# A hybrid decoder step: the two helper engines' work of a scan pair in another order, conv rows in another PSUM bank, the mixing between the last tiles, the first rows split first

**Profile.** The page is one execution under the profiler, slowest core; times in us unless marked ns, Lnnn a source line. Parts: engine busy times, 40 slices in busy tenths (PEclk is TensorE's granted clock), DMA queues, the critical chain, the costliest instruction groups (busy, mean ns, idle before and its releaser), DMA issues.

```text
span 1634.1 us, 21958 instructions
## 1 busy us (share of the span) xinstructions
PE 1492.4 (91%) x8487; PEld 877.9 (54%) x8488; DVE 609.4 (37%) x1335; ACT 372.9 (23%) x626; POOL 206.2 (13%) x303
## 2 busy tenths in 40 slices
PE   5999898989999999999999998997899899999986
PEld 4988777878799964443443443443244334434432
DVE  4785676675574414221221221311231212212213
ACT  4554545454353315100100100100011001001002
POOL 4022232323275000000000000000000000000000
PEclk9998988899899999999999999998999999999998
DMA  6532433434354473999999999999699999999994
GB/s 211 155 110 82 125 117 107 135 107 135 100 153 154 155 275 142 429 427 428 429 428 428 428 429 430 427 428 421 277 428 429 430 428 428 429 429 430 428 427 183
DMA packets 123471, 495.85 MB, mean 303 GB/s; under 512 B 7205, under 2 KB 95325, under 8 KB 98009
## 3 DMA queue, kind: packets, MB, share of 16 engines
q1 hardware_dynamic: 85216, 471.74, 71.0%
q10 hardware_dynamic: 35888, 18.88, 4.0%
q0 software_dynamic: 2304, 4.40, 0.9%
HBM read 483.65 MB, written 11.34 MB: 303 GB/s over the span
## 4 chain that ended last, share of the span: by engine, by line
PE 57%; DMA 27%; DVE 7%; issue 5%; ACT 2%; SPq 1%; POOL 1%; ACTq 0%; DVEq 0%; POOLq 0%
DMA ring_b<-in_w_gu 26%; PE bank L1306 16%; PE bank L1359 9%; PE bank L1145 6%; PE bank L827 3%; PE bank L836 3%; PE bank L1259 3%; PE bank L1056 2%; PE bank L1067 2%; PE bank L832 2%; PE bank L1160 2%; PE bank L829 2%; PE bank L808 1%; DVE arena L2131 1%; DMA ring<-in_w_in 1%
## 5 line engine op out<-in xcount | busy, mean ns | idle before, releaser
L1306 PE MATMUL bank<-ring_b,xe 128*64 128x512 f32 x1280 | 353.3, 618 | 43.2 <-DMA ring_b<-in_w_gu 43.2
L1306 PEld LDWEIGHTS bank<-ring_b,xe 128*64 128x64 f32 x1280 | 116.7, 142 | 264.1 <-issue 263.7
L1306 PE MATMUL bank<-ring,xe 128*64 128x512 f32 x768 | 226.0, 594 | 5.7 <-DMA ring<-in_w_gu 5.5
L1359 PE MATMUL bank<-ring,actT 128*64 128x512 f32 x768 | 228.8, 598 | 0.0
L1479 ACT ACTIVATE swi<-swi 128x256 f32<-128x256 f32 x66 | 27.4, 417 | 569.3 <-DVE swi L2352 569.3
L2352 DVE TENSOR_SCALAR swi<-bank 128x256 f32<-128x256 f32 x64 | 27.2, 425 | 340.2 <-PE bank L1306 335.1
L1145 PE MATMUL bank<-rounded,ring_r 128*128 128x320 f32 x912 | 134.3, 308 | 1.9 <-DVE ring_r L2179 1.9
L1145 PEld LDWEIGHTS bank<-rounded,ring_r 128*128 128x128 f32 x912 | 133.2, 188 | 3.1 <-DVE ring_r L2179 2.9
L782 POOL TENSOR_TENSOR kept<-take 128x256 bf16<-128x256 bf16 x15 | 9.2, 613 | 875.7 <-PE bank L1341 875.7
L1359 PE MATMUL bank<-ring_b,actT 128*64 128x512 f32 x256 | 114.5, 601 | 4.3 <-ACT actT L1831 4.3
L1306 PEld LDWEIGHTS bank<-ring,xe 128*64 128x64 f32 x768 | 75.0, 137 | 77.1 <-issue 77.1
(11 more groups left out here) (353 smaller groups left out, 2070.2 us busy)
## 6 DMA issues: line engine op xcount, KB each, us to landing
ring_b<-in_w_gu SPq DMA_DIRECT2D x83, 2048.0 KB, 17.1
ring<-in_w_down SPq DMA_DIRECT2D x50, 2048.0 KB, 18.8
ring<-in_w_gu SPq DMA_DIRECT2D x49, 2048.0 KB, 16.8
ring<-in_w_in SPq DMA_DIRECT2D x32, 1024.0 KB, 5.4
ring_b<-in_w_down SPq DMA_DIRECT2D x16, 2048.0 KB, 14.7
arena<-in_state_ssm ACTq DMA_DIRECT2D x16, 512.0 KB, 5.0
out<-arena ACTq DMA_DIRECT2D x16, 512.0 KB, 3.6
ring<-in_w_branch_ssd SPq DMA_DIRECT2D x8, 1024.0 KB, 5.3
```

The source lines that it names most:

```text
L1306: mm = pe.matmul(bank[q][side(h), :], xe[:, j, side(h)], moe_slot(2 * i + h)[:, 2 * FF * k + 512 * q:2 * FF * k + 512 * q + 512], start=Fa ...
L1359: mm = pe.matmul(bank[4 + half][side(h), :], actT[:, f, side(h)], w[:, D * k + 512 * half:D * k + 512 * half + 512], start=False, stop=(f ...
```

**Starting point.**

| what | before |
| --- | --- |
| time, median of 3 runs | 1639.19 us (1637.15 to 1639.44) |
| the profiled execution | 1635.9 us, its span 1634.1 us |
| TensorE matmuls busy | 1492.4 us (91% of the span) |
| VectorE busy | 609.4 us (37%) |
| ScalarE busy | 372.9 us (23%) |
| TensorE idle between 164 and 490 us | 24 us, of which 24.1 us behind a wait |
| DMA between 654 and 1634 us | 412 GB/s, engines 0.97 busy |
| granted TensorE clock, 164 to 490 us, by stretch | 0.79 to 1.00 |

**Task.**

```python
def hybrid_layer(x, conv_prefix, ssm_init, ...):
    hn = rmsnorm(x, norm_mix)
    proj = hn @ w_in
    z, xbc, dt_raw, uv, gates = jnp.split(proj, [SPLIT_Z, SPLIT_XBC, SPLIT_DT, SPLIT_UV], axis=-1)
    xpad = jnp.concatenate([conv_prefix.astype(xbc.dtype), xbc], axis=1)
    new_conv = xpad[:, -(CONV_W - 1):]
    conv = conv_b
    for k in range(CONV_W):
        conv = conv + xpad[:, k:k + l] * conv_w[k]
    xbc_act = jax.nn.silu(conv)
    xs, b_ssm, c_ssm = jnp.split(xbc_act, [D_INNER, D_INNER + SSD_GROUPS * D_STATE], axis=-1)
    ...
    dt = jax.nn.softplus(dt_raw.astype(jnp.float32) + dt_bias.astype(jnp.float32))
    y_ssd, new_ssm = ssd_chunked(xs, dt, a_log, ..., ssm_init)
    ...
    y_ssd = rmsnorm(y_ssd * jax.nn.silu(z), gnorm_w)
    u, v = jnp.split(jax.nn.gelu(uv, approximate=False), 2, axis=-1)
    v = layernorm(v, v_norm_w, v_norm_b)
    y_mlp = chunk_gmlp(u, v, w_spatial, b_spatial)
    g_ssd, g_mlp = jnp.split(jax.nn.sigmoid(gates), 2, axis=-1)
    merged = g_ssd * (y_ssd @ w_branch_ssd) + g_mlp * (y_mlp @ w_branch_mlp)
    h = x + merged @ w_out
    hf = rmsnorm(h, norm_ffn)
    return h + moe_ffn(hf, ...), new_conv, new_ssm, v
```

**Patch.** At the start, ScalarE and VectorE split the first weight tile, then the rows of the normalised input, then two more weight tiles; the transposed rows go round six banks in place of four. The layer norm's statistics are taken in two halves, and the transposes of the per-head time factors move from behind the fourth conv tile to the seventh v tile. The mixing of the gMLP branch, which stood behind the last conv tile, is placed between the last two conv tiles and behind them. In the scan, ScalarE reads the last tile of the pair before, copies the first state half, and exponentiates after VectorE has made the segments; the second state half and the chunk states are copied ahead of the conv rows, the stores, the silu and the remaining splits. The conv rows use bank 3, which `heads` also uses, behind the transposes of the next pair's x. VectorE takes the gated output ahead of the tile of the pair before, and its splits later. The core of the diff:

```diff
@@ -474,6 +474,7 @@
         MIX_BANKS = (5, 6, 3, 7)
+        ROWS_BANK = 3
         BRANCH = ([("mlp", 0), ("w", 2)] + [("y", i) for i in range(4)]
...
@@ -853,10 +854,10 @@
             for k in range(KD):
-                if k >= 4:
-                    pe.wait_ge(S["hnT_ready"], k - 3)
+                if k >= 6:
+                    pe.wait_ge(S["hnT_ready"], k - 5)
                 for c in range(3):
-                    mm = turn(bank[(2, 3, 6, 7)[k % 4]][:, tok(c)], hn[0:rows(c), c, k * P:k * P + P])
+                    mm = turn(bank[2 + k % 6][:, tok(c)], hn[0:rows(c), c, k * P:k * P + P])
                 mm.then_inc(S["hnT_psum"], 1)
...
@@ -887,21 +888,19 @@
                 turn_v(m - 1)
+                if m == 6:
+                    pe.wait_ge(S["dt_w"], 1)
+                    for kind, src in enumerate((0, None, 3, 4)):
+                        for c in range(3 if kind < 3 else 1):
+                            v = acumT[0:H, tok(c)] if src is None else dtmp[0:H, src, tok(c)]
+                            mm = turn(bank[4][0:rows(c), kind * 96 + c * H:kind * 96 + c * H + H], v)
+                    mm.then_inc(S["tm_psum"], 1)
             project("z", 0)
...
                 project("conv", n)
-
-            pe.wait_ge(S["dt_w"], 1)
-            for kind, src in enumerate((0, None, 3, 4)):
-                for c in range(3 if kind < 3 else 1):
-                    v = acumT[0:H, tok(c)] if src is None else dtmp[0:H, src, tok(c)]
-                    mm = turn(bank[4][0:rows(c), kind * 96 + c * H:kind * 96 + c * H + H], v)
-            mm.then_inc(S["tm_psum"], 1)
-            project("conv", 4)
-            project("conv", 5)
...
@@ -918,19 +917,25 @@
                 for i in range(count):
-                    mm = turn(bank[2][0:STATE_ROWS, i * P:i * P + P], pack[:, first + i, :])
+                    mm = turn(bank[ROWS_BANK if g else 2][0:STATE_ROWS, i * P:i * P + P], pack[:, first + i, :])
                 mm.then_inc(S["cs_psum"], 1)
...
             pe.wait_ge(S["ws_ready"], 2)
+            pe.wait_ge(S["v_ready"], 3)
+            mix(0)
+            mix(1)
+            project("conv", 4)
+            mix(2)
+            mix(3)
+            project("conv", 5)
             last_rows(0, 0)
-            pe.wait_ge(S["v_ready"], 3)
-            for g in range(4):
-                mix(g)
+            mix(4)
+            mix(5)
             pe.wait_ge(S["cs_ready"], 1)
             last_rows(0, 1)
-            for g in range(4, GH):
-                mix(g)
+            mix(6)
+            mix(7)
...
@@ -943,7 +948,7 @@
                     else:
-                        pe.wait_ge(S["seg_ready"], PAIRS)
+                        pe.wait_ge(S["e_ready"], PAIRS)
                     for k in range(KD):
...
@@ -994,7 +999,10 @@
                 if j:
-                    pe.wait_ge(S["seg_ready"], j)
+                    pe.wait_ge(S["e_ready"], j)
+                    jj, after_g = (j - 1) % 4, (j - 1) // 4 + 1
+                    if jj >= 2 and after_g < G:
+                        pe.wait_ge(S["cs_ready"], 2 * after_g + jj - 1)
                 else:
...
@@ -1082,17 +1090,15 @@
                     open_group(j // 4)
-                elif jj >= 2 and after_g < G:
-                    pe.wait_ge(S["xw_ready"], j + 1)
-                    last_rows(after_g, jj - 2)
                 if three:
...
                 if j + 1 < PAIRS:
-                    if jj >= 2 and after_g < G:
-                        pe.wait_ge(S["cs_ready"], 2 * after_g + jj - 1)
                     turn_x(j + 1)
+                if jj >= 2 and after_g < G:
+                    pe.wait_ge(S["e_ready"], j + 1)
+                    last_rows(after_g, jj - 2)
                 beside_half(j, 1 + k)
...
@@ -1499,11 +1505,12 @@
             act.wait_ge(S["ident_ready"], 1)
-            for q in range(3):
-                split_tile(q)
+            split_tile(0)
             for k in range(KD):
                 act.wait_ge(S["hnT_psum"], k + 1)
-                act.copy(hn_hi[:, k, :], bank[(2, 3, 6, 7)[k % 4]][:, 0:T]).then_inc(S["hn_hi_ready"], 1)
+                act.copy(hn_hi[:, k, :], bank[2 + k % 6][:, 0:T]).then_inc(S["hn_hi_ready"], 1)
+            for q in range(1, 3):
+                split_tile(q)
...
@@ -1582,11 +1589,12 @@
                 act.wait_ge(S["cs_psum"], 2 * g + part + 1)
+                b = bank[ROWS_BANK if g else 2][0:STATE_ROWS]
                 if part == 0:
-                    act.copy(csout[32 * g:32 * g + STATE_ROWS, 0:512], bank[2][0:STATE_ROWS, :]
+                    act.copy(csout[32 * g:32 * g + STATE_ROWS, 0:512], b[:, :]
                              ).then_inc(S["cs_ready"], 1)
                 else:
-                    act.copy(csout[32 * g:32 * g + STATE_ROWS, 512:768], bank[2][0:STATE_ROWS, 0:2 * P]
+                    act.copy(csout[32 * g:32 * g + STATE_ROWS, 512:768], b[:, 0:2 * P]
                              ).then_inc(S["cs_ready"], 1)
...
@@ -1612,7 +1620,7 @@
-                act.wait_ge(S["head_psum"], j + 1)
+                act.wait_ge(S["seg_ready"], j + 1)
                 if j >= 2:
...
@@ -1678,6 +1686,9 @@
                     read_u(n)
+            def split_after(tile):
+
+                kind, n = tile
                 if kind != "gs":
...
@@ -1701,34 +1712,37 @@
-            late = []
+            convolved = []
             for j in range(PAIRS):
                 jj, after_g = j % 4, j // 4 + 1
-                tiles = beside(j)
+                tiles, late = beside(j), beside(j - 1)[-1] if j else None
+                if j:
+                    read_beside(late)
+                    convolved += [n for kind, n in (late,) if kind == "conv"]
+                read_state(j, 0)
                 read_heads(j)
-                read_state(j, 0)
                 exponent(j)
...
                     read_b(j // 4)
-                elif jj >= 2 and after_g < G:
+                read_state(j, 1)
+                read_chunk_states(j)
+                if jj >= 2 and after_g < G:
                     read_rows(after_g, jj - 2)
                 if j:
-                    store_states(j - 1)
-                for n in late:
-                    silu(n)
-                late = []
+                    split_after(late)
                 if len(tiles) == 3:
                     read_beside(tiles[0])
-                    late += [n for kind, n in tiles[0:1] if kind == "conv"]
-                read_state(j, 1)
-                read_chunk_states(j)
-                for tile in tiles[-2:]:
-                    if tile == tiles[-1]:
-                        for n in late:
-                            silu(n)
-                        late = []
-                    read_beside(tile)
-                    late += [n for kind, n in (tile,) if kind == "conv"]
+                if j:
+                    store_states(j - 1)
+                for n in convolved:
+                    silu(n)
+                if len(tiles) == 3:
+                    split_after(tiles[0])
+                read_beside(tiles[-2])
+                split_after(tiles[-2])
+                if len(tiles) == 3 and tiles[0][0] == "conv":
+                    silu(tiles[0][1])
+                convolved = [n for kind, n in tiles[len(tiles) - 2:-1] if kind == "conv"]
             act.wait_ge(S["decay_ready"], PAIRS)
...
@@ -1923,12 +1937,13 @@
+            split_tile(0)
             for k in range(KD):
-                if k in (0, 2, 5):
-                    split_tile((0, 2, 5).index(k))
                 dve.wait_ge(S["hn_hi_ready"], k + 1)
-                dve.tensor_tensor(hn_lo[:, k, :], bank[(2, 3, 6, 7)[k % 4]][:, 0:T], hn_hi[:, k, :].bitcast(F32),
+                dve.tensor_tensor(hn_lo[:, k, :], bank[2 + k % 6][:, 0:T], hn_hi[:, k, :].bitcast(F32),
                                   ALU.subtract).then_inc(S["hnT_ready"], 1)
+            for q in range(1, 3):
+                split_tile(q)
...
@@ -1999,17 +2014,36 @@
                               ).then_inc(S["dt_w"], 1)
+            stats = ysum[:, 0:36].rearrange("p (c n) -> p c n", c=3)
+
+            def half_stats(half):
+
+                for c in range(3):
+                    r = rows(c)
+                    i = dve.bn_stats(stats[0:r, c, 6 * half:6 * half + 6], vtok[0:r, c, hb(c, half)])
+                link(i)
+
             for m in range(3, 8):
...
                 split_tile(m + 5)
+                if m == 3:
+                    dve.wait_ge(S["vt_ready"], 4)
+                    half_stats(0)
+                if m == 5:
+                    link(dve.memset(tm[:, :, :], 0.0))
+                    dve.wait_ge(S["tm_psum"], 1)
+                    dve.tensor_copy(tm[:, 0:3, 0:2 * H],
+                                    bank[4][:, 0:288].rearrange("p (a b) -> p a b", a=3)[:, :, 0:2 * H])
+                    dve.tensor_copy(tm[0:NS, 0:3, 2 * H:3 * H],
+                                    bank[4][0:NS, 0:288].rearrange("p (a b) -> p a b", a=3)[:, :, 2 * H:3 * H])
```

(40 more changed lines are left out.)

**After the run.** The edit saved 3.5% of the run time.

The changed kernel takes 1581.03 us (median of four executions, 1577.8 to 1581.75) against 1638.17 us for the kernel before in the same comparison: a ratio of 0.965, 95% interval 0.963 to 0.967, so 57 us less. The forecast was 1620 us, with 1606 to 1634 us as its range.

The account below looks back on a forecast made before the run. TensorE was taken to bound the kernel to about 570 us, expert weights from about 654 us; about 19 us saved, less 3 us new waits, plus 3 us clock, gives 19 us: 1620 us, range 1606 to 1634 us.

Parts of the forecast that it names:

- waits of TensorE on ScalarE in the scan: In the scan, TensorE waits for ScalarE's state and conv-row copies; 15 of 18.1 us taken as removed.
- the start and the mixing: Before the scan: most of the mixing's 2.2 us and of the first normalised rows' 2.0 us stall saved.
- a faster clock: TensorE's granted clock, called the unsure term, may rise with fewer gaps; 3 us of gain counted.
- new waits: States are stored and loaded later in a pair; 3 us allowed for new waits there and on VectorE.
- a denser TensorE may be held lower: Caveat to the clock gain: TensorE with fewer gaps may get a lower granted clock; no size given.
- The path: TensorE's time saved before the merge comes off the end nearly whole; nothing later changes.
- the main wait: In the scan, `new_state` waits 9.7 us in all for ScalarE's copy of the second state half.
- The 5.6 us behind the conv rows: In the scan, transposes wait 3.1 + 2.5 us for ScalarE to empty bank 2; moving rows to bank 3 removes it.
- The fear of late state loads: Late state loads cost some 14 pairs 2 us each, 28 us against 19 gained, near 1648 us; slower 0.09.

**Why the prediction had the direction and a third of the size.**

The forecast was 19 us of gain, 1620 us; 57 us were measured. It had counted 15 us for waits of TensorE on ScalarE in the scan, 4 us for the start and the mixing, 3 us for a faster clock, less 3 us for new waits.

The main cause of the outcome is the new order of the helper engines' work in the scan. TensorE hardly waits there any more, and for that reason its clock stays at the higher level nearly throughout: of the 51.8 us by which the scan became shorter, 21.1 us are waits that are gone and 30.7 us are the same matmuls taking less time. With this order alone, and everything ahead of the scan as before, the kernel took 1585.0 us, against 1633.9 us for the kernel before beside it.

The term that was mis-sized is the clock. The prediction said "I count 3 us of gain" and allowed that a denser TensorE may be held lower. It was about 30 us: in the scan TensorE's busy time for the same matmuls fell from 295.8 to 265.0 us, while the granted clock rose from 0.89 to 0.98 of its higher level of 2.4 GHz. The figure that the prediction itself gave for the clock, 0.87 between 245 and 286 us, already means about 5 us in those 41 us alone (an estimate, 0.13 x 41 us), so 3 us for the whole scan did not follow from it. That the gaps caused the low clock was shown by filling them: the kernel before, with useless matmuls put where TensorE waited in each pair, ran its scan at 0.98, was busy for the same 265.0 us without the added work, and took 1615.2 us against 1633.9 us beside it. The Trainium skill, on the page "TensorE: Matmul & The Clock Gate", section "A second HAM failure mode: psum-queue depth-cycling", tells of a kernel in which short idle times between groups of matmuls, coming often enough, made the clock swing between its two levels; the traces here agree, with 0.89 where 22.4 us of idle time lay scattered over the scan and 0.98 where 1.4 us were left.

The path was right, and so was the main wait: time saved before the merge did come off the end nearly whole (55.8 us up to the end of the scan, 54 us of the span), and TensorE had waited for ScalarE's copies of the states, which stood behind work that nobody waits for. With the copies of the second state half, the chunk states and the conv rows alone put back behind the stores, the silus and the splits, TensorE waited 12.8 us for the state copy again (in the slowest execution, the one profiled), and the kernel took 1604.5 to 1624.6 us in three of four executions and 1631.1 us in the fourth, against 1581.0 us. By the three, that is 24 to 44 of the 57 us; what the earlier copy of the first state half and the later exponentials gave was not tried apart. The waits were sized fairly well: 15 us were counted, and 19.0 us of waits for ScalarE's copies went, which is all of them in the scan. The 3 us allowed for new waits were not needed: the other waits fell too, from 3.4 to 1.4 us.

One reason given for the waits was wrong. The 5.6 us behind the conv rows were to go because the rows got another bank. With the rows back in bank 2 and at their old place, but ScalarE in its new order, the scan took 266.4 us, as with bank 3, and the kernel 1577.5 us. In the kernel before ScalarE came late to those rows: in the pair looked at, its copy began 2.0 us after their transposes ended, behind a wait of 1.02 us for VectorE's segments; in the kernel with bank 2 and the new order the copy was done before the transposes of x were due. Which of the reordered steps made it timely (the segments, which no longer wait for ScalarE's first exponentials, or the earlier copy of the first state half) was not tried by itself.

The start and the mixing were right, and small: the scan begins 4.0 us earlier, and with everything ahead of it as before the kernel took 1585.0 us, 4 us more than the changed kernel, and its scan 266.9 us. The first projection starts at 25.2 us instead of 27.6 us, so about 2 us of this come from the earlier rows.

The fear of late state loads did not come true. The load is issued later in a pair, but no wait of TensorE in the changed kernel's scan ends on it.

**What to carry to other kernels.**

Where the granted clock of a stretch lies under 1.00 and TensorE has short waits there again and again, a microsecond of wait may cost more than a microsecond: here 21.1 us of waits took 30.7 us of slower matmuls with them. Before undoing the waits, fill them with useless matmuls: whether the clock rises, and by how much the other matmuls get shorter, tells in one run what the waits cost beyond their own length. And on an engine that works in order, put first the instruction that another engine is waiting for, and table loads, stores and splits behind it, before giving the data a further buffer.

**What the runs showed of the hardware.**

Adding 24.9 us of matmuls to a scan bound by TensorE, in its waits, made the kernel 19 us faster. The gaps that did this were short: the scan of the kernel before has 27 waits of 0.8 us on average (22.4 us of idle time), the longest 2.3 us. After one wait of 1.09 us the granted clock was 0.50, which is the lower level of 1.2 GHz, from 147.73 to 152.40 us. Even the changed kernel has two slow spells in the scan, at 234 and at 305 us, each some 2.6 us after the end of a 0.46 us wait of `new_state`: the eight last matmuls of the tile there took 2.15 and 1.85 us instead of 1.33 us. A third such wait, which ended at 161.41 us, was followed by none: the clock stayed at 1.00. Whether idle time alone does it, or only beside the small matmuls that stand around it in a pair, was not separated.

On one chip the kernels with such gaps also scattered more. The kernel before ran there from 1621.44 us (granted clock of the whole run 0.971) to 1642.69 us (0.958), and three executions of the one with late state copies from 1604.52 us (0.971) to 1624.57 us (0.959), while each kernel with the gaps removed or filled stayed within 6 us. In the first comparison the kernel before stayed within 5.3 us, so gaps do not always scatter the time.
